# Eight-core DeltaNet and GLA trunk: order of slab loads, place of diagonal matrices and halos, layout of small parameters

### What is the reference?

```python
def hybrid_layer(x, ...):                     # x (8, 2048, 1024), two layers
    proj = jnp.einsum("btd,de->bte", x, w_in) # 1024 -> 3608
    (dn_q, dn_k, dn_v, dn_z, dn_b, dn_a, g_q, g_k, g_v, g_z, g_r) = _split(proj, IN_SIZES)
    dn_qkv = jax.nn.silu(causal_short_conv(concat([dn_q, dn_k, dn_v]), conv_w))   # 4 taps, per channel
    q, k = l2norm(cq) * DK ** -0.5, l2norm(ck)
    o_dn = gated_delta_rule_chunked(q, k, v, g, beta)    # needs a triangular solve per chunk
    o_dn = head_rms_norm(o_dn, dn_norm_g) * silu(dn_z)
    o_gla = gla_chunked(gq, gk, gv, log_f)
    o_gla = head_rms_norm(o_gla, gla_norm_g) * silu(g_z)
    y = jnp.einsum("bte,ed->btd", concat([o_dn, o_gla]), w_out)
    return layer_norm(DEEPNORM_ALPHA * x + y, ln_g, ln_b)
```

### What was edited?

Slab loads of GpSimd's queue are issued at other places, among them inside the solver and after the wait for `xy_in`. The diagonal matrices (`conv_weights`) and five zero fills go from GpSimd to VectorE. The convolution's weights and the 24 gate columns come as rows already laid out in DRAM, one transfer each. The halos of the keys of an odd turn are written in the even turn, before the solver. `load_x` of odd turns stands later.

```diff
-    conv_d = din("conv_wt", [DEPTH, 1536, 4])
+    conv_d = din("conv_rows", [128, DEPTH * 12 * 4])
+    w8_d = din("w_gates", [128, DEPTH * KC * 24])
 # SyncE
-            for l in layers:
-                params(convw[:, l], conv_d[l].rearrange("(n p) j -> p n j", p=128))
-            e.wait_ge(S["consts_ready"], 1)
+            params(convw[:].rearrange("p l n j -> p (l n j)"), conv_d)
+            e.wait_ge(S["state_zero"], 1)
 # GpSimd, start
             load_w(0, K_)
+            e.dma_start(out=w8[:].rearrange("p l k c -> p (l k c)"), in_=w8_d).then_inc(S["w8_in"], 16)
             for l in layers:
-                e.dma_start(out=w8[:, l, :, 0:8], in_=wl[:, :, 2048:2056]).then_inc(S["w8_in"], 16)
-                e.dma_start(out=w8[:, l, :, 8:24], in_=wl[:, :, 3592:3608]).then_inc(S["w8_in"], 16)
                 e.dma_start(out=w2[:, l, :], in_=w2_d[l]).then_inc(S["w2_in"], 16)
             load_x(2)
-            load_w(0, Q_)
-            load_w(0, GQK_)
...
-            e.memset(XY16[:], 0.0)
-            e.memset(TT[:], 0.0)
-            e.memset(S_bf[:], 0.0)
-            e.memset(gS[:], 0.0)
-            e.memset(qhz[:], 0.0)
...
-            conv_weights(0, 0, 0)
-            conv_weights(0, 0, 1)
...
             e.wait_ge(S["nA_ready"], 1)
+            e.wait_ge(w_in[K_], 16)
+            load_w(0, Q_)
+            load_w(0, GQK_)
 # GpSimd, the loop
-                if it > FIRST:
+                if it > FIRST and it % 2 == 0:
                     load_x(it + 7)
-                if it == -4:
-                    load_w(0, V_)
-                    load_w(0, Z_)
-                if it == -3:
-                    load_w(0, VG_)
-                if it == -2:
-                    load_w(0, ZG_)
-                    load_w(0, WO0_)
-                    load_w(0, WO1_)
-                if it == 12:
-                    e.wait_ge(*a_filled("PJ1", 11))
-                    load_w(1, K_)
-                    (conv_weights(1, 0, 0 and 1))
-                if it == 13:
-                    e.wait_ge(*a_filled("PJ3", 12))
-                    load_w(1, Q_)
-                    load_w(1, GQK_)
-                    (conv_weights(1, 1, 0 and 1))
-                if it == 14:
-                    e.wait_ge(*a_filled("CV3", 13))
-                    load_w(1, V_)
-                    (conv_weights(1, 2, 0 and 1))
                 if it % 2 == 0:
...
                     if main:
                         norm_scale_G(c)
+                    if stages(it + 1)[4]:
+                        halo_in("PJ0", it + 1)
+                        halo_in("PJ1", it + 1)
                     if pre1:
                         e.wait_ge(S["vq_in"], 16 * (b + 1))
                         stepped(e.tensor_copy(out=Wq[:, 1:240:34], in_=Vq[:, 1:240:34]))
                         join_pairs()
+                        if it == -2:
+                            load_w(0, VG_)
+                            load_w(0, ZG_)
+                        if it == 12:
+                            e.wait_ge(*a_filled("PJ1", 11))
+                            load_w(1, K_)
+                        if it == 14:
+                            e.wait_ge(*a_filled("Z", 14))
+                            load_w(1, Z_)
                         join(4)
+                        if it == 14:
+                            e.wait_ge(*a_filled("VG", 14))
+                            load_w(1, VG_)
                         join(8)
                         e.tensor_copy(out=Xq[:], ...).then_inc(S["sol_ready"], 1)
-                    if it == 14:
-                        e.wait_ge(*a_filled("ZG", 14))
-                        load_w(1, VG_)
-                        load_w(1, Z_)
-                        load_w(1, ZG_)
                 else:
                     if keys:
-                        halo_in("PJ0", it)
-                        halo_in("PJ1", it)
                         halo_out("PJ0", it)
...
                         tt(sqs[:], kT[:], kT[:], ALU.mult).then_inc(S["sqk_ready"], 1)
+                    if it > FIRST:
+                        load_x(it + 7)
+                    if it == -3:
+                        load_w(0, V_)
+                        load_w(0, Z_)
+                    if it == -1:
+                        e.wait_ge(S["xy_in"], 32)
+                        load_w(0, WO0_)
+                        load_w(0, WO1_)
+                    if it == 13:
+                        e.wait_ge(*a_filled("PJ3", 12))
+                        load_w(1, Q_)
+                        load_w(1, GQK_)
+                    if it == 15:
+                        e.wait_ge(*a_filled("ZG", 14))
+                        load_w(1, ZG_)
                     if pre2:
                         halo_out("PJ2", it)
                         halo_out("PJ3", it)
+                    if it == 13:
+                        load_w(1, V_)
 # VectorE
-            e.wait_ge(S["consts_ready"], 1)
+            (the five fills of above)
             e.memset(S32[:], 0.0)
             e.memset(R32[:], 0.0).then_inc(S["state_zero"], 1)
             e.wait_ge(S["state_zero"], 1)
+            e.wait_ge(S["consts_ready"], 1)
+            e.wait_ge(S["params_in"], 16 * 5)
+            conv_weights(0, 0, 0)
+            conv_weights(0, 0, 1)
             e.wait_ge(S["dtb_ready"], 1)
+            (in the loop, at the head of turns -2, -1, 13, 14 and 15: two conv_weights each)
```

More of the change, by code:

```diff
@@ L391, in pool_prog @@
             load_w(0, K_)
+            e.dma_start(out=w8[:].rearrange("p l k c -> p (l k c)"), in_=w8_d).then_inc(S["w8_in"], 16)
             for l in layers:
-                wl = w_in_d[l].rearrange("(k p) c -> p k c", p=128)
-                e.dma_start(out=w8[:, l, :, 0:8], in_=wl[:, :, 2048:2056]).then_inc(S["w8_in"], 16)
-                e.dma_start(out=w8[:, l, :, 8:24], in_=wl[:, :, 3592:3608]).then_inc(S["w8_in"], 16)
                 e.dma_start(out=w2[:, l, :], in_=w2_d[l]).then_inc(S["w2_in"], 16)
             load_x(2)
-            load_w(0, Q_)
-            load_w(0, GQK_)
             e.memset(zero3[:], 0.0)
@@ L446, in pool_prog @@
             e.tensor_scalar(out=nA[:], in0=nA[:], scalar1=-1.0, scalar2=None, op0=ALU.mult).then_inc(S["nA_ready"], 1)
-            e.wait_ge(S["w8_in"], 32 * DEPTH)
+            e.wait_ge(S["w8_in"], 16)
             e.tensor_scalar(out=w8[:, :, :, 0:4], in0=w8[:, :, :, 0:4], scalar1=-1.0, scalar2=None,
@@ L546, in pool_prog @@
                 c = it
-                if it > FIRST:
+                if it > FIRST and it % 2 == 0:
                     load_x(it + 7)
-                if it == -4:
-                    load_w(0, V_)
-                    load_w(0, Z_)
-                if it == -3:
-                    load_w(0, VG_)
-                if it == -2:
-                    load_w(0, ZG_)
-                    load_w(0, WO0_)
-                    load_w(0, WO1_)
-                if it == 12:
-                    e.wait_ge(*a_filled("PJ1", 11))
-                    load_w(1, K_)
-                    e.wait_ge(*a_filled("CV1", 11))
-                    conv_weights(1, 0, 0)
-                    conv_weights(1, 0, 1)
-                if it == 13:
-                    e.wait_ge(*a_filled("PJ3", 12))
-                    load_w(1, Q_)
-                    load_w(1, GQK_)
-                    conv_weights(1, 1, 0)
-                    conv_weights(1, 1, 1)
-                if it == 14:
-                    e.wait_ge(*a_filled("CV3", 13))
-                    load_w(1, V_)
-                    conv_weights(1, 2, 0)
-                    conv_weights(1, 2, 1)
                 if it % 2 == 0:
@@ L581, in pool_prog @@
                         halo_out("PJ1", it)
-                        if it == -2:
-                            conv_weights(0, 1, 0)
-                            conv_weights(0, 1, 1)
                     row_scale(c - 1)
@@ L619, in pool_prog @@
                         tt(sqs[:], qT[:, b % 2], qT[:, b % 2], ALU.mult).then_inc(S["sqq_ready"], 1)
-                    if it == -1:
-                        conv_weights(0, 2, 0)
-                        conv_weights(0, 2, 1)
                     if pre2:
@@ L1139, in x_turned @@
                 evac("XT", it, xT[:, (x5 // 2) % 3, :, chunk_sl(x5)], src, AF.Copy)
-            e.wait_ge(S["params_in"], 16 * (4 + DEPTH))
+            e.wait_ge(S["params_in"], 16 * 5)
             act(nA[:], alog[:], AF.Exp).then_inc(S["nA_exp"], 1)
@@ L1367, in statistics, with conv_weights @@
                 e.bn_aggr(out=mv[:], in_=bn[:]).then_inc(S["mv_ready"], 1)
-            e.wait_ge(S["consts_ready"], 1)
+            def conv_weights(l, kind, k):
+                tile = CONV_TILE[kind] + 2 * k
+                cw = convw[:, l, tile:tile + 2, :].rearrange("p a j -> p (a j)")
+                tt(dgw[:, 4 * tile:4 * tile + 8], ident[:].unsqueeze(1).broadcast_to([128, 8, 128]),
+                          cw.unsqueeze(2).broadcast_to([128, 8, 128]), ALU.mult).then_inc(S["dgw_ready"], 1)
+            e.memset(XY16[:], 0.0)
```

(29 more changed lines are left out.)

### Where does the old version spend its time?

One profiled execution on the slowest core, in us unless ns is written; L12 is line 12 of the kernel. 1 busy time (PEld: TensorE's weight loads), 2 busy tenths in 40 slices (PEclk: granted clock), 3 DMA queues, 4 the chain that ended last, 5 costly groups with the idle time before them and its releaser, 6 DMA issues.

```text
span 1258.5 us, 34498 instructions; the slowest of 8 cores (1244.0 to 1258.5 us)
## 1 busy us (share of the span) xinstructions
PE 997.6 (79%) x12240; PEld 722.4 (57%) x12240; DVE 594.0 (47%) x1210; ACT 540.6 (43%) x1459; POOL 530.9 (42%) x1051
## 2 busy tenths in 40 slices
PE   1728889898888889897785886979898988898773
PEld 1516566565666566565553664756666667576441
DVE  0111455546364555545353353555546465565544
ACT  1402636364444636362361442635444554636241
POOL 7433352717144361728154225171625444352511
PEclk9868999999899999998897998999999999999896
DMA  9993131312113131434448273131221313131300
GB/s 98 164 131 81 29 81 29 97 28 50 52 45 82 45 82 29 95 63 67 101 79 125 58 145 81 29 84 26 58 61 44 81 45 73 37 73 30 80 35 34
DMA packets 143364, 85.76 MB, mean 68 GB/s; under 512 B 95552, under 2 KB 130400, under 8 KB 143200
## 3 DMA queue, kind: packets, MB, share of 16 engines
q1 hardware_dynamic: 115648, 56.17, 18.3%
q0 software_dynamic: 27552, 27.38, 15.8%
HBM read 83.13 MB, written 27.79 MB: 88 GB/s over the span
## 4 chain that ended last, share of the span: by engine, by line
PE 35%; DMA 19%; POOL 17%; ACT 12%; issue 11%; DVE 3%; SPq 2%; POOLq 1%; ACTq 0%; DVEq 0%
PE A L667 20%; PE I L667 11%; POOL s L365 10%; DMA XY<-wd 8%; DMA wd<-Xq 6%; ACT ET L1075 3%; POOL rs L365 2%; ACT L1075 2%; ACT gA L1075 2%; DMA convw<-conv_wt 2%; DMA vd<-V 2%; DVE xr L1273 2%; ACT og L1075 1%; DMA Vq<-vd 1%; ACT oT L1075 1%
## 5 line engine op out<-in xcount | busy, mean ns | idle before, releaser
L667 PE MATMUL A<-xT,w 128*128 128x256 bf16 (+1 forms) x2176 | 282.2, 286 | 32.1 <-ACT zD L1075 12.1
L667 PEld LDWEIGHTS A<-xT,w 128*128 128x128 bf16 (+1 forms) x2176 | 212.3, 102 | 77.1 <-issue 39.8
L667 PE MATMUL A<-w,xT 128*128 128x512 bf16 x768 | 195.1, 400 | 11.7 <-DMA w<-w_in 11.7
L667 PE MATMUL A<-raw,dgw 128*128 128x256 f32 x768 | 122.9, 304 | 56.4 <-POOL raw L462 43.4
L667 PEld LDWEIGHTS A<-raw,dgw 128*128 128x128 f32 x768 | 104.3, 198 | 66.0 <-issue 60.7
L667 PE MATMUL A<-w,oT 128*128 128x512 bf16 x512 | 120.7, 385 | 6.2 <-ACT zG L1075 2.7
L667 PEld LDWEIGHTS A<-w,xT 128*128 128x128 bf16 x768 | 73.2, 102 | 89.8 <-issue 25.9
L365 POOL TENSOR_TENSOR rs<-vv,mhalf 128x4 f32<-128x4 f32 x64 | 90.6, 1416 | 9.2 <-POOL vv L365 0.2
L1273 DVE SCALAR_TENSOR_TENSOR xr<-xr,A 128x512 f32<-128x512 f32 x64 | 43.5, 679 | 96.6 <-PE A L667 96.6
L667 PEld LDWEIGHTS A<-w,oT 128*128 128x128 bf16 x512 | 48.0, 99 | 69.2 <-issue 20.9
L470 POOL CAST halo<-raw 128x6 fp32r<-128x6 f32 x96 | 17.9, 186 | 164.7 <-DVE raw L1280 113.5
(11 more groups left out here) (183 smaller groups left out, 2164.9 us busy)
## 6 DMA issues: line engine op xcount, KB each, us to landing
xr<-x SPq DMA_DIRECT2D x32, 512.0 KB, 4.7
w<-w_in POOLq DMA_DIRECT2D x14, 1024.0 KB, 20.4
xa<-x POOLq DMA_DIRECT2D x32, 256.0 KB, 4.2
vd<-V SPq DMA_DIRECT2D x32, 256.0 KB, 2.6
XY<-wd SPq DMA_DIRECT2D x32, 256.0 KB, 5.2
x<-xr SPq DMA_DIRECT2D x16, 512.0 KB, 3.6
y<-xr SPq DMA_DIRECT2D x16, 512.0 KB, 2.8
w<-w_out POOLq DMA_DIRECT2D x4, 1024.0 KB, 25.5
```

The costliest lines, as they stand in the source:

```text
L667: return e.matmul(out, lhsT=lhsT, rhs=rhs, start=start, stop=stop)
```

### How fast was the old version?

| what | before |
|---|---|
| median of 3 runs | 1269.81 us (1267.34 to 1271.68) |
| the profiled execution: its time, and the span of its slowest core | 1260.33 us, 1258.5 us |
| busy share PE, DVE, ACT, POOL | 79%, 47%, 43%, 42% |
| chain that ended last: PE, DMA, POOL, ACT, issue | 35%, 19%, 17%, 12%, 11% |
| median us to landing: w<-w_in, vd<-V, XY<-wd | 20.4, 2.6, 5.2 |
| first halves of V's stores issued at (us) | 51.8, 140.5, 209.6, 279.2, 353.1, 423.2, 493.4, 561.9, 643.5, 740.6, 809.0, 879.8, 949.7, 1017.9, 1085.0, 1152.0 |

### What was expected?

In steady work TensorE and the solver's round trip through DRAM were taken to share the path. From 1269.8 us, minus 20 (start), minus 25 (layer boundary), plus 2 (steady work) gave 1227 us, range 1208 to 1247.

### Did it help?

Change in run time: -2.6%.

| what | before | after |
|---|---|---|
| median of 4 runs | 1269.84 us | 1237.06 us |
| ratio after/before, 95% interval | | 0.974 (0.9718 to 0.9762) |
| the profiled execution: its time, slowest core's span | 1260.33 us, 1258.5 us | 1236.66 us, 1235.1 us |
| busy share PE, DVE, ACT, POOL | 79%, 47%, 43%, 42% | 80%, 50%, 44%, 41% |
| chain that ended last: PE, DMA, POOL, issue | 35%, 19%, 17%, 11% | 43%, 12%, 13%, 14% |

A forecast was written before the change was run, and what follows sets the result against it.

The forecast's parts named there:

- Steady work: net cost 2 us: Steady blocks: two halo copies before the solver cost 5 us over 15 blocks, mostly paid back by TensorE's smaller halo waits.
- Start: 20 us: Kernel start: first projections about 10 us earlier, 12 us off V's store and Vq's read, less 2 us for slab issues.
- Layer boundary: 25 us net: Two long intervals between V stores, 40 us in excess: shorter waits and quieter transfers, less added costs, gain 25 us net.
- 15 for halos: Layer boundary: writing halos ahead removes about 15 us of TensorE's waits.
- most of 11.7 for a slab: Layer boundary: issuing Z's slab in the middle of the solver removes most of TensorE's 11.7 us slab wait.
- 5 for quiet transfers: Layer boundary: quiet transfers remove some 5 us.
- some 9 for later issues, longer solver and diagonals: Layer boundary costs: K's slab 20 us later, three 0.9 us slab issues in the solver, diagonals 2 us in three turns.
- The strongest way to slower: Late K, Z, gated Z slabs each add 10 to 15 us wait; K's wait delays start; near 1275 us; slower 0.04.

### Why was the prediction right about the time and wrong about where it comes from?

The change took the kernel from 1269.8 to 1237.1 us, ratio 0.974 (0.9718 to 0.9762). The forecast was 1227 us with a range of 1208 to 1247, from a start 20 us shorter, a layer boundary 25 us shorter and steady work 2 us longer. The sign and the range held, the range partly by luck: by the mean over the cores the start gained 5 us and the boundary 13.5, some 26 us less than forecast, and the steady blocks, forecast to lose 2 us, gained about 10.

**The main cause is two moves of GpSimd's DMA issues away from the solver's round trip.** With only the load of x of the odd turns moved behind the squares, the kernel before took 1251.2 us against 1268.1 us for the kernel before beside it, ratio 0.9856 (0.9797 to 0.9915). With the seven slab issues of layer 1 moved as well it took 1234.5 us, ratio 0.9726 (0.9687 to 0.9765), as much as the whole change. Taken out of the changed kernel one at a time, the same two parts cost 21 us (load of x) and 15 us (slabs). The profiled executions show each at work in its own stage (us between V stores, mean over the eight cores, each good to 1 or 2 us):

| kernel | span's start to 2 | 2 to 8, layer 0 | 8 to 11, boundary | 11 to 14, layer 1 |
|---|---|---|---|---|
| before | 140.0 | 414.8 | 247.9 | 206.6 |
| load of x of odd turns moved alone | 141.8 | 404.9 | 248.0 | 203.4 |
| that, and the slabs of layer 1 moved | 138.1 | 407.8 | 234.1 | 203.3 |
| the whole change | 134.8 | 407.3 | 234.4 | 203.6 |
| whole, load of x back at the head | 133.1 | 422.2 | 240.4 | 209.9 |
| whole, slabs of layer 1 back | 133.1 | 406.4 | 256.1 | 204.2 |
| whole, key halos back behind the solver | 132.3 | 406.5 | 231.1 | 202.5 |

In the kernel before, the load of x is worth 10 us in layer 0, 3 us in layer 1 and nothing at the boundary (in the changed kernel 15, 6 and 6); the slabs are worth 14 us at the boundary (22 in the changed kernel) and nothing that is clear elsewhere. The parts add up to more than the whole, since the halos ahead and the diagonals on VectorE seem to have cost some us each.

**"Steady work: net cost 2 us" was the step that failed.** It priced the two halo copies that now stand before the solver and did not look at what else moved in the same turn. Before, GpSimd issued the 256 KB load of x right after it had finished the solver's result, while SyncE stored that result, and the step from that store to the read that waits for it took 4.9 us instead of the 2.7 us that it takes alone. Over the 13 blocks that have such a load that is at most 29 us (13 times 2.2), on a path that TensorE waits for at its end; 18 us came back in the time when the load alone was moved. Part of the 18 us seems to have another source: in the kernel before, the load's issue of 0.66 us also stood ahead of the key halos on GpSimd. With the load moved alone, TensorE's wait for XY from 110 to 440 us fell from 5.9 to 2.3 us and that for the halos from 3.1 to nothing (cores' medians). In the changed kernel, where the halos stand ahead of the solver, putting the load back raised only the wait for XY, from 2.0 to 9.5 us, so there the slower store is what costs. TensorE's granted clock moved as well, from 0.969 to 0.979 between V stores 2 and 8 with the load moved alone, and 3.3 of the 9.9 us of that stretch are shorter busy time of TensorE; whether the clock rose because the waits fell was not tried. The trace of before showed the slow step, since in the last three blocks, which have no x to load, it takes 2.7 us, and the slowest core's wait for XY from 110 to 440 us was 11.0 us; the prediction called these waits little and put no term on the load of x.

The Trainium skill, "DMA: Bandwidth & Descriptors", section "Queues, rings and completion order", says that each DMA engine takes turns between the queues that have work for it, a packet at a time. The trace agrees as far as it can: the step of a short store on SyncE's queue grows when GpSimd's queue is busy, from 2.7 us to 4.9 us beside one 256 KB load and to 16.4 us beside slabs.

**"Start: 20 us" was mis-sized.** By the cores' median V's first store came 4.7 us earlier, the read of XY 12 us earlier, but V's second store only 5.4 us earlier. The parameters did land early (13.8 instead of 25.2 us), but the first projection then waited for K's slab until 21.3 us, and V's store took 13.1 us instead of the 14.1 of before, while the value and Z slabs issued 12 us ahead of it were still in flight, until 62 us. Only the read of Vq shortened, by 10.6 us (slowest cores). Of the 12 us at the XY read 7 were given back before the next V store. In that stretch TensorE stood 3.8 us (median of the cores, 100 to 145 us) in gaps that the profile puts down to nothing, where it had next to none before. The output slabs, loading at that time, do not explain them: with the old slab order of layer 0 put back these slabs had landed by 89 us, and the gaps between 100 and 145 us came to 4.2 us. Their cause is open. With the old layout of the parameters put back the kernel took 5 us more by the ratios and 8 us by the mean span of the cores, so most of what the start gained seems to come from there; with the old slab order of layer 0 it took 1 us more, which is within the scatter.

**"Layer boundary: 25 us net" had the right place and wrong parts.** The two long intervals fell from 80.9 and 97.9 to 76.1 and 89.4 us, 13 us, and the slabs' places are worth 15 to 17 us by two comparisons: with only these slabs put back the changed kernel took 15 us more, and with them moved beside the load of x the kernel before took 17 us less. Of its terms (15 for halos, most of 11.7 for a slab, 5 for quiet transfers, less some 9 for later issues, longer solver and diagonals) the sum is 21 to 23 us rather than 25. The wait for a slab fell from 11.7 to 5.9 us, half of what was said. The term of 5 us for quiet transfers was too small: the step from the solver's store to its read fell from 6.6 and 12.6 us in the two long blocks to 2.7 and 3.0 (cores' medians), 13.5 us in all, and TensorE's wait for XY from 12.1 to 1.7 us; with the slabs put back the step took 13.6 and 12.9 us. How the gain divides between this step and the wait for a slab was not tried. But the 15 us for "halos ahead" were nothing: the wait for halos behind the solver (20.4 us, cores' median) was replaced by one for the squares, which GpSimd also makes behind its solver (17.5 us). With the halos put back behind the solver the kernel took 1232.1 us, some 5 us less than the change (6 by the mean span of the cores). A wait for a busy engine moves to the next thing wanted of it; it goes away only when the engine is there earlier.

**The diagonal matrices on VectorE** were forecast to cost 2 us in each of three turns. With them put back on GpSimd the ratio to the kernel before was 0.9671 (0.9612 to 0.973), 9 us less than the change, and 7 us less by the mean span of the cores, so their move seems to have cost; as the intervals overlap, the size is open. Layer 1's were also made one turn earlier there, so whether the engine or the turn did it is not shown. One call, eight diagonals, takes 1.25 us on VectorE and 1.9 us on GpSimd, so a shorter call did not make a shorter kernel: in turn 14 the chain runs through VectorE (1.22 us of `dgw`, behind 0.98 us of gap) just ahead of the next V store. The Trainium skill's "GPSIMD Engine Reference", section "Performance versus the Vector engine", has a two-operand addition of 2048 columns of f32 1.96 times slower on GpSimd than on VectorE. The trace has a smaller gap: these calls of 1024 columns, multiplications, were 1.5 times slower.

The strongest way to slower that was named, slabs issued late and landing after they are wanted, hardly came about: TensorE's waits for slabs in the boundary are 5.9 us in one piece, half of what they were.

### What carries over to other kernels?

Follow a round trip through DRAM leg by leg and compare each leg in blocks that carry other traffic with blocks that carry none: a difference of 2 us a block looks small in each wait and was among the two largest terms here. A bulk load that nobody needs soon belongs where the short transfers rest; in this kernel the moment when GpSimd had just ended the critical step was a bad one for it, as it slowed the store of the result and stood ahead of GpSimd's next work. Before crediting the removal of a wait, ask what the waiting engine wants next, and from whom.

### What did the runs show of the hardware?

A single 256 KB load on GpSimd's queue nearly doubled the step from a 64 KB store to its dependent read on SyncE's queue (4.9 us against 2.7 us); it went back and forth with the place of the load in two kernels. Slabs of 1 MB in flight made it 6.6 and 12.6 us in the kernel before and up to 16.4 us in a run with the slabs put back. Moving the 13 loads of 0.66 us of issue each was worth 18 and 21 us in two kernels, more than the issues themselves, 9 us in all, and less than the 29 us of the longer stores.
